# Output product of the first mixer: two weight slots on the recurrent rows multiplied during the output norm

## The diff under test

The four first slots are loaded in another order: slots 0 and 1 hold the last 1024 rows of `w_out` (those of `ob`) for columns 0 to 255 and 256 to 511, slots 2 and 3 the first 1024 rows of the same columns. `first_out(0)` is multiplied as soon as the first head of the last pair is done, into banks 2 and 3; the sums of the squares follow; `first_out(1)` goes into banks 0 and 1 before the broadcast. The broadcast is made in two groups of four heads, both in banks 4 to 7, and the multiplication by it in two halves with a new step `on_half` between. The parts of slots 2 and 3 are made inside the norm, and of the four rounds of the loop of the output product the first is written out.

```diff
     for i in range(4):
-        load(S_OUT, i, 0, wov[:, 8 * (i % 2):8 * (i % 2) + 8, 256 * (i // 2):256 * (i // 2) + 256])
+        load(S_OUT, i, 0, wov[:, 8 - 8 * (i // 2):16 - 8 * (i // 2), 256 * (i % 2):256 * (i % 2) + 256])
...
# TensorE
+    def first_out(slot):
+        kh, u = 1 - slot // 2, slot % 2
+        b = 2 * ((S_OUT // 2 + u) % 2)
+        wh, wl = slot_parts(S_OUT, slot, 8)
+        pe.wait_ge(m.split_done, S_OUT + slot + 1)
+        for k in range(8):
+            for n in range(2):
+                last = products(ps[:, b + n, 0:NT], wh[:, k, 128 * n:128 * n + 128], wl[:, k, 128 * n:128 * n + 128],
+                                m.Bh[:, 8 * kh + k, :], m.Bl[:, 8 * kh + k, :], kh == 1 and k == 0, kh == 0 and k == 7)
+        last.then_inc(m.slot_used, 1)
+
+    pe.wait_ge(m.head_end, HG + 1)
+    pe.wait_ge(m.mixl_done, 1)
+    first_out(0)
     pe.wait_ge(m.head_end, HG + 2)
     pe.wait_ge(m.on_sq, BASE["on_sq"] + 1)
     for h in range(HG):
         last = mm(ps[0:16, 5, 0:NT], sel[:, 15 - h:31 - h], m.sqg[:, h, :], h == 0, h == HG - 1)
     last.then_inc(m.on_sum, 1)
+    first_out(1)
     pe.wait_ge(m.on_ref, BASE["on_ref"] + 1)
-    for h in range(HG):
-        last = to_all(m.rs8[0:8, :], h, h)
-    last.then_inc(m.on_mm, 1)
+    for g in range(2):
+        if g:
+            pe.wait_ge(m.on_half, BASE["on_half"] + 1)
+        for h in range(4):
+            last = to_all(m.rs8[0:8, :], 4 * g + h, 4 + h)
+        last.then_inc(m.on_mm, 1)
     pe.wait_ge(m.og_done, BASE["og_done"] + 1)
     pe.wait_ge(m.mixl_done, 2)
-    with pe.Fori(0, 4) as t:
+    first_out(2)
+    first_out(3)
+    with pe.Fori(1, 4) as t:
         k16(S_OUT, t, *B, None, 0)
...
# ScalarE
     A(m.rs8[0:8, :], m.rs8[0:8, :], ACT.Sqrt).then_inc(m.on_rt, 1)
+    split(S_OUT, 2, 0)
+    split(S_OUT, 3, 0)
     act.wait_ge(m.og_done, BASE["og_done"] + 1)
     A(m.Bh[:, 0:8, :], m.conv[:, 0:8, :], ACT.Copy).then_inc(m.mixh_done, 1)
...
-    with act.Fori(0, 4) as t:
+    for u in range(2):
+        split(S_OUT, u + 4, 0)
+        f_round(u, 1, C_FFN, m.Ah)
+    with act.Fori(1, 4) as t:
         k16(S_OUT, t, lambda u: f_round(t * 2 + u, 1, C_FFN, m.Ah))
...
# VectorE
     TT(m.rs8[0:8, :], m.rs8[0:8, :], m.nf8[0:8, :], MUL).then_inc(m.on_ref, 1)
+    split(S_OUT, 2, 0)
     dve.wait_ge(m.on_mm, BASE["on_mm"] + 1)
     dve.wait_ge(m.z_act, 4)
     o = m.conv[:, 0:8, :]
-    own.after(TT(o, o, ps[:, :, 0:NT], MUL))
+    TT(o[:, 0:4], o[:, 0:4], ps[:, 4:8, 0:NT], MUL).then_inc(m.on_half, 1)
+    dve.wait_ge(m.on_mm, BASE["on_mm"] + 2)
+    own.after(TT(o[:, 4:8], o[:, 4:8], ps[:, 4:8, 0:NT], MUL))
     STT(o, o, m.par[:, C_GN:C_GN + 1], m.z[:], MUL, MUL).then_inc(m.og_done, 1)
+    split(S_OUT, 3, 0)
     dve.wait_ge(m.mixh_done, 2)
     dve.wait_ge(m.o_lru, 32)
     TT(m.Bl[:, 0:8, :], o, f(m.Bh[:, 0:8, :]), SUB).then_inc(m.mixl_done, 1)
...
-    with dve.Fori(0, 4) as t:
+    for u in range(2):
+        dve.wait_ge(m.slot_used, S_OUT + u + 3)
+        b = 2 * ((S_OUT // 2 + u) % 2)
+        add_to_h(u, ps[:, b:b + 2, 0:NT])
+        split(S_OUT, u + 4, 0)
+        f_low(u, 1, C_FFN, m.Ah, m.Al)
+    with dve.Fori(1, 4) as t:
         k16(S_OUT, t, res(t))
```

More of the change, by code:

```diff
@@ L122 @@
 STEPS = {
-    "pe_steps": """par_tr hist_tr lcs_tr lo_tr cs_tr l2_sum:2 l2_mm:4 cs2_tr scal_tr on_sum on_mm c_mm:2 kp_rot ctok_tr:4 qp_rot ckn_tr ov_mm ov_tr yr_mm""",
+    "pe_steps": """par_tr hist_tr lcs_tr lo_tr cs_tr l2_sum:2 l2_mm:4 cs2_tr scal_tr on_sum on_mm:2 c_mm:2 kp_rot ctok_tr:4 qp_rot ckn_tr ov_mm ov_tr yr_mm""",
     "act_steps": """lam_ln l2_sq:2 l2_rt beta_e a_ln eg_done kde_done on_sq on_rt c_sq:2
@@ L126 @@
     "dve_steps": """par_done hist_done lam_abs lcsr_done lo_done ob_done lrow_done
-    csr_done:2 l2_inv ba_done l2_ref a_abs l2_done:3 gc_done l2_done2 dl_done csr2_done nbg_done scal_done on_inv on_ref og_done kpr_done
+    csr_done:2 l2_inv ba_done l2_ref a_abs l2_done:3 gc_done l2_done2 dl_done csr2_done nbg_done scal_done on_inv on_ref on_half og_done kpr_done
     c_inv cn_done cql_done kpe_done ckl_done ctok_done:6 qp_done yr_inv yr_done""",
@@ L248, in semaphores @@
         m.lo_done = m.ob_done = m.lrow_done = m.l2_inv = m.l2_ref = m.l2_done = m.l2_done2 = m.a_abs = m.gc_done = \
-        m.dl_done = m.nbg_done = m.scal_done = m.on_inv = m.on_ref = m.og_done = m.kpr_done = m.c_inv = \
+        m.dl_done = m.nbg_done = m.scal_done = m.on_inv = m.on_ref = m.on_half = m.og_done = m.kpr_done = m.c_inv = \
         m.cn_done = m.cql_done = m.kpe_done = m.ckl_done = m.ctok_done = m.qp_done = m.yr_inv = m.yr_done = sem("dve_steps")
```

## What the kernel has to compute

```python
o, s_new = _gated_delta(q, k, v, beta, g, s0)
o = _rmsnorm(o, gdn_norm_g) * jax.nn.silu(z.astype(f32).reshape(B, L, GDN_HEADS, GDN_DV))
...
_, hs = lax.associative_scan(_lin_comb, (a, bt), axis=1)
ob = hs * jax.nn.gelu(ly.astype(f32))
mix = jnp.concatenate([o.reshape(B, L, GDN_WIDTH), ob], axis=-1).astype(hn.dtype) @ w_out
...
h = h + mix
h = h + jnp.square(jax.nn.relu(_rmsnorm(h, norm_ffn_g[i]) @ w_up[i])) @ w_down[i]
```

## Baseline

| what | value |
|---|---|
| time, median of 3 runs | 3172.3 us (3170.67 to 3175.01) |
| the profiled execution's own time | 3171.3 us |
| its span | 3169.5 us |
| PE busy, share of the span | 3034.8 us, 96% |
| DVE busy | 1601.1 us, 51% |
| ACT busy | 1136.4 us, 36% |
| chain that ended last | PE 91%, DVE 5%, ACT 2% |
| granted PE clock, whole span | 0.963 |
| granted PE clock, 600 to 617 us / 617 to 622 / 622 to 628 | 0.90 / 0.68 / 0.70 |
| granted PE clock, 628 to 633 / 633 to 641 / 641 to 651 | 0.94 / 0.50 / 0.50 |
| granted PE clock, 651 to 660 / 660 to 670 | 0.71 / 1.00 |
| PE busy, 617 to 622 / 628 to 633 / 641 to 651 | 1.67 / 0.24 / 0.00 us |
| `Wl` of one slot on DVE (L1774) in 660 to 700 us | 2.29 us |
| `Wh` of one slot on ACT (L1329) in 660 to 700 us | 1.91 us |

### Profiler output for the unedited kernel

How to read it: one execution, slowest core, us unless ns; L and a number is a source line. 1 busy time by engine, 2 the same in 40 slices (tenths; PEclk the granted TensorE clock), 3 DMA queues, 4 the chain that set the end, 5 groups by cost and what they waited for, 6 DMA issues and landing times.

```text
span 3169.5 us, 52723 instructions
## 1 busy us (share of the span) xinstructions
PE 3034.8 (96%) x21878; PEld 2881.8 (91%) x21878; DVE 1601.1 (51%) x1740; ACT 1136.4 (36%) x1110; POOL 151.8 (5%) x139
## 2 busy tenths in 40 slices
PE   8999899889999999999999789989999999999998
PEld 7999877689999999999999777569999999999997
DVE  6577655545434444444466554335544434444454
ACT  4563411123333333334344233223433333334334
POOL 4011000011000000000011000002000000000001
PEclk9999967789999999999999899989999999999999
DMA  6554401235555555555544342455555555555542
GB/s 202 160 160 122 130 29 28 69 104 166 159 168 163 165 166 160 170 159 168 163 156 134 112 133 61 129 166 174 160 160 170 161 166 164 162 169 160 170 150 94
DMA packets 455785, 456.57 MB, mean 144 GB/s; under 512 B 22120, under 2 KB 440105, under 8 KB 455575
## 3 DMA queue, kind: packets, MB, share of 16 engines
q1 hardware_dynamic: 455690, 455.23, 46.6%
HBM read 446.97 MB, written 8.22 MB: 144 GB/s over the span
## 4 chain that ended last, share of the span: by engine, by line
PE 91%; DVE 5%; ACT 2%; issue 1%; POOL 0%; DMA 0%; ACTq 0%; SPq 0%; DVEq 0%; POOLq 0%
PE ps L1299 88%; PE ps L1306 3%; ACT Wh L1329 1%; DVE Wl L1774 1%; DVE TT L2120 0%; DVE S L2143 0%; DVE ckT L2335 0%; DVE hT L1803 0%; DVE mx L2347 0%; DMA xtok<-in_x_prompt 0%; DVE Al L1834 0%; ACT L1329 0%; DVE gt L2228 0%; DVE gt L2226 0%; DVE rc L2252 0%
## 5 line engine op out<-in xcount | busy, mean ns | idle before, releaser
L1774 DVE TENSOR_TENSOR Wl<-W,Wh 128x2048 fp32r<-128x2048 f32 (+2 forms) x408 | 909.1, 2230 | 1072.8 <-ACT Wh L1329 1072.5
L1329 ACT ACTIVATE Wh<-W 128x2048 fp32r<-128x2048 f32 (+2 forms) x408 | 758.0, 1860 | 1170.9 <-PE ps L1299 1170.6
L1299 PE MATMUL ps<-Ah,Wh 128*128 128x288 f32 x3344 | 992.0, 297 | 16.1 <-DVE Wl L1774 16.1
L1299 PE MATMUL ps<-Ah,Wl 128*128 128x288 f32 x3344 | 989.7, 296 | 0.0
L1299 PE MATMUL ps<-Al,Wh 128*128 128x288 f32 x3344 | 989.6, 296 | 0.0
L1299 PE MATMUL ps<-Bh,Wh 128*128 128x288 f32 x2704 | 798.0, 295 | 10.3 <-DVE Bl L2162 10.3
L1299 PE MATMUL ps<-Bh,Wl 128*128 128x288 f32 x2704 | 799.3, 296 | 0.0
L1299 PE MATMUL ps<-Bl,Wh 128*128 128x288 f32 x2704 | 799.3, 296 | 0.0
L1299 PEld LDWEIGHTS ps<-Ah,Wh 128*128 128x128 f32 x3344 | 629.3, 188 | 21.4 <-DVE Wl L1774 13.5
L1299 PEld LDWEIGHTS ps<-Al,Wh 128*128 128x128 f32 x3344 | 629.8, 188 | 0.6
L1299 PEld LDWEIGHTS ps<-Ah,Wl 128*128 128x128 f32 x3344 | 629.6, 188 | 0.3
(11 more groups left out here) (421 smaller groups left out, 2363.6 us busy)
## 6 DMA issues: line engine op xcount, KB each, us to landing
W<-in_w_up SPq DMA_DIRECT2D x128, 1024.0 KB, 5.3
W<-in_w_down SPq DMA_DIRECT2D x128, 1024.0 KB, 5.5
W<-in_w_in_a SPq DMA_DIRECT2D x48, 1024.0 KB, 5.5
W<-in_w_ple_gate SPq DMA_DIRECT2D x32, 1024.0 KB, 5.5
W<-in_w_out_a SPq DMA_DIRECT2D x16, 1024.0 KB, 5.6
CK<-in_cache_ckv SPq DMA_DIRECT2D x64, 256.0 KB, 2.5
W<-in_w_o_c SPq DMA_DIRECT2D x16, 1024.0 KB, 5.6
W<-in_w_in_c SPq DMA_DIRECT2D x8, 1024.0 KB, 5.4
```

Source lines behind the costliest of these rows:

```text
L1299: return m.nc.tensor.matmul(out, w, x, start=start, stop=stop)
L1329: last = A(x, w, ACT.Copy)
L1774: last = TT(low, w, f(high), SUB)
```

## Forecast, written ahead of the run

PE was taken to bound the kernel, idling in the output norm. Two slots moved there end the four slots at 665.5 against 679.26, 13.8 us gained, shaded to 13: 3159.5 us, between 3156.5 and 3166.

## Measured

New time over old: 0.9949, so faster.

With the change the kernel took 3157.71 us (median of 7 runs, 3155.62 to 3165.71) against 3172.3 (7 runs, 3168.72 to 3181.3): ratio 0.9949, 95% interval 0.9934 to 0.9965. It is faster, by 14.6 us of the medians and by 11 to 21 us by the interval (0.0035 and 0.0066 of 3172.3). The two profiled executions, 3171.3 and 3157.92 us, differ by 13.4. Executions of one kernel spread: those of the kernel before, on all chips of this study, took 3168.43 to 3183.77 us, and the mean clock that they were granted fell as the time rose; so what the change moves is read in the trace first.

A forecast was written before the change was run, and what follows sets the result against it.

The forecast's parts named there:

- the sum: Output norm through the fourth slot: four slots end at 665.5 against 679.26, so 13.8 us gained.
- Start of the first slot at 618.7: Start of the norm: slot 0 may start once one head of the last pair is done, practically at 618.7 us.
- PE has then not paused, so I take full clock: Slot 0 ahead of the sums of squares: at full clock it takes 6.4 us and ends at 625.1.
- The final shading of the sum: Whole forecast: one slot at the low clock was likely enough to lower the gain from 13.8 to 13 us.
- Sums 4.0 us at full clock: Sums of the squares behind slot 0: 4.0 us instead of 5.56, ending at 629.1.
- 4.75 us for the roots: Roots after the sums in the norm: they follow 4.75 us later, at 633.9.
- the second slot held against the broadcast: Between sums and broadcast: roots are ready at 633.9, but slot 1 holds PE until 635.5.
- Two broadcast groups of 2.0 us: Broadcast in the norm: two groups of 2.0 us each; with the multiplications they end at 644.9.
- DVE splitting slot 3 ahead of `Bl`: End of the norm: DVE adds slot 3's low part (2.3 us) and `Bl` (2.6); slot 2 starts at 650.1.
- A cold third slot of 9.0 us and a warm fourth of 6.4: Output product behind the norm: 9.0 and 6.4 us end the four slots at 665.5.
- The way to lose that the prediction named: Clock stays 0.50 through the norm: slots cost 11.5 us each, slot 3 ends near 683.4, 3176 us; slower given 0.03.

## Looking back

### Why the prediction had the cause right and the size too small

The main cause of the gain is that two weight slots of the output product, 12.74 us of PE time at full clock, are multiplied while PE otherwise waits for the output norm. The trace shows it in one number: from the start of the norm's squares to the end of the fourth slot the kernel before needed 59.0 us and the changed one 47.0. It is shown by two runs: with both slots multiplied behind the norm again the gain vanished (ratio 0.9993, interval 0.9978 to 1.0009), and with the same 96 matmuls run in the norm but thrown away it vanished too (0.9997, 0.9981 to 1.0012), and the stretch from the squares to the fourth slot was 12.66 us longer than with the change.

The prediction named this cause. It forecast 13 us gained, 3159.5 us, range 3156.5 to 3166. Measured were 3157.71 us as a median, and a gain of 16.2 us by the ratio, which would be 3156.1, just under the range.

The step that failed: the prediction took the gain in the norm for the whole gain and put the rest of the program at nothing, without a reason. Of the 16.2 us the norm holds 12.0; 4.2 lie elsewhere.

- 1.4 us are the net of differences far behind the norm in the two profiled executions, in code that the change does not touch. The largest is one of the clock: 35 transposes took 6.16 us before, at 0.50 for most of that time, and 4.06 after, at 1.00.
- The other 2.8 us do not show in these two executions, which differ by 13.4 us; they lie in the other executions of the same kernels. Of 38 executions of the kernel before in the later sets, 21 had a mean granted clock of 0.962 or less. Of the 11 of the changed kernel one had, and it took 3165.71 us, where the others took 3154.9 to 3158.08. In a second set of runs of both kernels on one chip the ratio says 17.8 us, but the medians of the executions before at 0.963 and after at 0.965 or 0.966 differ by 14.0. Whether the change makes the low-clock executions rarer or its 11 were lucky stays open.

Inside the norm another step failed, the other way: the sum gave 13.8 us and the norm gave 12.0. With the norm summed rightly the forecast would have lain further from the measured gain, so that the two errors partly cancel is luck. Step by step:

- Start of the first slot at 618.7: right, 618.61.
- "PE has then not paused, so I take full clock", 6.4 us for that slot: this step failed. PE did not pause, but the clock was 0.50 from 618.6 to about 622 us all the same, and the slot took 8.1 us (618.61 to 626.72). The sums ended at 630.8 instead of 629.1, and each later time carries these 1.7 us. The final shading of the sum, from 13.8 to 13, was for a slot at the low clock, and was too small.
- Sums 4.0 us at full clock (measured 4.05), 4.75 us for the roots (4.7), the second slot held against the broadcast (which could start at 637.27, predicted 635.5: the same 1.7 late): right.
- Two broadcast groups of 2.0 us: 2.20 and 2.61, as the clock fell within the second, after a pause of 1.45 us. Together 0.8 us short.
- DVE splitting slot 3 ahead of `Bl`: it costs nothing extra, as it fills the time in which DVE waits for the copy on ACT (2.19 us idle before, 2.28 of splitting after). The product was to start at 650.1 and came at 652.43, by the 1.7 and the 0.8.
- A cold third slot of 9.0 us and a warm fourth of 6.4: 8.4 and 6.35. The slots ended at 667.2, 1.7 us later than the predicted 665.5.

The listed terms of the sum give 644.7 and 649.8 where the prediction states 644.9 and 650.1, and 13 us off 3172.3 would be 3159.3; none of this decides the outcome.

The way to lose that the prediction named, a clock of 0.50 through the whole norm, came true in part in one run: with only the first slot in the norm PE then paused 4.76 us, the broadcast ran at the low level (8.40 us), and the stretch shrank by 2.3 us where the slot itself is 6.4. With a slot only between sums and broadcast it shrank by 7.0, and the broadcast took 5.61 us. So it is the slot right ahead of the broadcast that kept the clock up where it mattered.

The Trainium skill ("TensorE: Matmul & The Clock Gate", Part 1) says that throttled is the default state and that activity releases it. The traces agree where the matmuls are dense: after 622 us the full level (1.00 from 623 to 641 us) held until the second broadcast group. They do not bear it out at 618.6, where the profile shows PE busy for 1.40 of 1.40 us and the clock at 0.53.

### What to carry to other kernels

Where a busy engine waits for a long chain on others, look for work that is ready by then and whose results are only added later. What it is worth is its own time, less what it pushes the chain: here two slots of 6.37 us gave 12.0 us. Put a piece of it in the pause ahead of a small matmul that sits on that chain: here a slot in that place alone gave 7.0 us, more than its own time, since the clock stayed up and 8 us of broadcast became 5.6. Tell moved work from a higher clock by running the same matmuls there and throwing them away. And before a sum for one place is stated as the gain of a whole program, look at how far executions of the same kernel lie apart, here 15 us, and at which clock each ran.

### What the hardware showed that I had not expected

The granted clock fell at 618.6 us, and stayed at 0.50 for a while, in the kernel before, where PE was idle then, and equally in the changed one, where it was busy without a pause (0.55 and 0.53 in the window from 618.60 to 620.00). What PE did before the fall was the same in both: the matmuls of the last heads, the last eight of them with 32 rows and 512 columns, at full clock from 612 us on. In the run with one slot ahead of the sums and the other three behind the norm, the low level lasted far longer; windows of PE there (length, busy time and matmuls, granted clock, DMA share, GB/s):

```profile
615.00:617.00 2.00, 1.98 (x9) 0.50 0.00 0
...
626.00:628.00 2.00, 2.00 (x3) 0.50 0.00 0
...
635.00:637.00 2.00, 2.00 (x17) 1.00 1.04 370
```

By the profile PE was busy all this time, from 623 to 630 us with these eight matmuls (7.17 us; with the change they took 3.67, at 1.00), and had half the clock from 615 to 634 us; it rose only under the dense slot, which had begun at 630. A busy PE in the profile is thus no sign of a full clock. The work ahead of the norm, the same in all kernels here, ended anywhere from 618 to 632 us.
